# Turning new keys and memory keys and values on VectorE in 32x32 squares, with 128-byte rows in the stores

## The edit

The steps memturn and kturn leave the plan, and with them 52 transposes on TensorE and 20 copies on ScalarE. VectorE's `transpose` now writes the `tok` buffer straight from the channel-major copy in SBUF (`kst`, `kf`), turning each 32x32 square in its place; it does so when it comes to leave the next memkv step (or the last u step), and for keys just ahead of its copy of the same block of v. The squares stay on the partitions of their channels' block, so a row of 32 partitions holds 32-channel pieces, and SyncE puts each piece in its place in DRAM: four DMAs per buffer, one for each group of 32 partitions, in rows of 128 bytes (eight for the last key block, with the sample tokens). In SyncE's order the four stores of a memkv step stand in the next memkv step, behind that step's weight load and ahead of the next one's; those of a key block stand in the vturn step ahead of the store of v.

```diff
@@ outputs seen in squares
+    QUAD = 32
-    kp_out = new_fox_k_p.rearrange("l a (t p) h d -> p (l a t) (h d)", p=P)
-    mk_out = new_mem_k_p.rearrange("l a (t p) h d -> p (l a t) (h d)", p=P)
+    k_squares = new_fox_k_p.rearrange("l a (t r) h d -> r (l a t) (h d)", r=QUAD)
+    k_squares_s = ks_out.rearrange("(t r) c -> r t c", r=QUAD)
+    mem_squares = [m.rearrange("l a (t r) h d -> r (l a t) (h d)", r=QUAD) for m in (new_mem_k_p, new_mem_v_p)]
@@ the plan
             add("memkv", n, src=...)
-            if n:
-                add("memturn", n - 1, blocks=1, halves=1)
         add("u", g + 1, src=win[:, :, C_U + (g + 1) * P:C_U + (g + 2) * P])
-    add("memturn", 2 * MH - 1, blocks=1, halves=1)
...
         add("v", p, src=win[:, :, 2 * FW + p * P:2 * FW + (p + 1) * P])
-        add("kturn", p, halves=3)
         add("vturn", p, halves=3, hi=3)
@@ SyncE
+            def squares(n, y, lo, hi):
+                return tok[tok_buf(n)][quadrant(y), lo // 4:hi // 4, :].rearrange("p t (b r) -> p (t b) r", r=QUAD)
+
+            def store_memory(n):
+                if n % 2 == 0:
+                    emptied(sp, at["memkv", n, 0].b)
+                    sp.dma_start(mem_kt[:, n // 2, :], kst[0][:]).then_inc(kst_stored, 16)
+                sp.wait_ge(tok_full, n + 1)
+                for y in range(4):
+                    lo = n // 2 * P + QUAD * y
+                    sp.dma_start(mem_squares[n % 2][:, :, lo:lo + QUAD],
+                                 squares(n, y, 0, 4 * MT)).then_inc(tok_stored[tok_buf(n)], 16)
+
+            def store_keys(p, j):
+                n = tok_use("kturn", p, j)
+                sp.wait_ge(tok_full, n + 1)
+                count = 4 * min(3, QT - 3 * j)
+                for y in range(4):
+                    cs = slice(p * P + QUAD * y, p * P + QUAD * (y + 1))
+                    sp.dma_start(k_squares[:, 12 * j:12 * j + count, cs],
+                                 squares(n, y, 0, count)).then_inc(tok_stored[tok_buf(n)], 16)
+                    if j == 2:
+                        sp.dma_start(k_squares_s[:, :, cs], squares(n, y, 8, 12)).then_inc(tok_stored[tok_buf(n)], 16)
...
-                    if s.kind == "memturn" and s.i % 2 == 0:
-                        emptied(sp, at["memkv", s.i, 0].b)
-                        sp.dma_start(mem_kt[:, s.i // 2, :], kst[0][:]).then_inc(kst_stored, 16)
+                    if s.kind == "memkv" and s.i:
+                        store_memory(s.i - 1)
+                    if s.kind == "u" and s.i == BT - 1 and x == 5:
+                        store_memory(2 * MH - 1)
+                    if s.kind == "vturn":
+                        store_keys(s.i, x)
@@ TensorE: transposes of memturn and kturn gone
-                if s.kind == "memturn":
-                    emptied(pe, at["memkv", s.i, 0].b)
-                    for t in range(MT):
-                        last = nc.tensor.transpose(dst[:, t * P:(t + 1) * P], kst[s.i % 2][:, t * P:(t + 1) * P], ident[:])
...
@@ ScalarE: their copies gone
                 if s.kind == "memkv":
                     if s.i >= 2:
-                        finished(act, at["memturn", s.i - 2, 0].b)
+                        act.wait_ge(tok_full, s.i - 1)
...
-                elif s.kind in ("memturn", "kturn"):
-                    n = tok_use(s.kind, s.i, j)
-                    tok_free(act, s.kind, s.i, j, n)
-                    w = MT if s.kind == "memturn" else 3
-                    act.wait_ge(tok_full, n)
-                    nc.scalar.activation(tok[tok_buf(n)][:, 0:w, :], src[:, 0:w * P].rearrange("p (t c) -> p t c", c=P),
-                                         ACT.Copy).then_inc(tok_full, 1)
-                    act.wait_ge(tok_full, n + 1)
-                    act.sem_inc(free, 1)
@@ VectorE
+            def turned_squares(kind, i, j):
+                n = tok_use(kind, i, j)
+                tok_free(dve, kind, i, j, n)
+                emptied(dve, at["memkv", i, 0].b if kind == "memturn" else at["k", i, 0].b + j)
+                raw = kst[i % 2][:] if kind == "memturn" else kf[:, cols(j)]
+                w = MT if kind == "memturn" else 3
+                nc.vector.transpose(tok[tok_buf(n)][:, 0:w, :].rearrange("p t c -> p (t c)"), raw).then_inc(tok_full, 1)
...
+                elif s.kind == "memkv":
+                    if s.i:
+                        turned_squares("memturn", s.i - 1, 0)
+                elif s.kind == "u":
+                    if s.i == BT - 1 and j == 0:
+                        turned_squares("memturn", 2 * MH - 1, 0)
                 elif s.kind == "v":
+                    turned_squares("kturn", s.i, j)
                     finished(dve, b)
```

More of the change, by code:

```diff
@@ L543, in tok_buf, with tok_stores @@
             return n % NTOK if n < 2 * MH + 6 * BT else n % 2
+        def tok_stores(n):
+            if n < 2 * MH:
+                return 4
+            return (4, 4, 8, 1, 1, 2)[(n - 2 * MH) % 6] if n < 2 * MH + 6 * BT else 1
         tok_sent, tok_by, tok_by_pair = [], [0] * NTOK, []
@@ L551, in encoder_program @@
             tok_sent.append(tok_by[tok_buf(n)])
-            tok_by[tok_buf(n)] += 32 if 2 * MH <= n < 2 * MH + 6 * BT and n % 3 == (2 * MH + 2) % 3 else 16
+            tok_by[tok_buf(n)] += 16 * tok_stores(n)
         def tok_free(eng, kind, i, j, n):
@@ L561, in tok_free, with quadrant @@
                     eng.wait_ge(prod_stored[m], 16 * 3 * i)
+        def quadrant(y):
+            return slice(QUAD * y, QUAD * (y + 1))
         def load_weights(sp, c):
@@ L963, in _ @@
                         beside_sp(*what)
-                    if s.kind == "memturn" and s.i % 2 == 0:
-                        emptied(sp, at["memkv", s.i, 0].b)
-                        sp.dma_start(mem_kt[:, s.i // 2, :], kst[0][:]).then_inc(kst_stored, 16)
-                    if s.kind in ("memturn", "kturn", "vturn") or s.kind == "qm" and x % 2:
+                    if s.kind == "memkv" and s.i:
[4 more added lines that the diff above has]
+                        store_keys(s.i, x)
+                    if s.kind == "vturn" or s.kind == "qm" and x % 2:
                         j = x // 2 if s.kind == "qm" else x
@@ L972, in _ @@
                         cs = slice(s.i * P, (s.i + 1) * P)
-                        if s.kind == "memturn":
-                            cs = slice(s.i // 2 * P, (s.i // 2 + 1) * P)
-                            sp.dma_start((mv_out if s.i % 2 else mk_out)[:, :, cs], buf[:, 0:MT, :]).then_inc(stored, 16)
-                        elif s.kind == "qm":
+                        if s.kind == "qm":
                             sp.dma_start(mem_q[:, s.i, cols(j)], buf[:].rearrange("p t c -> p (t c)")).then_inc(stored, 16)
                         else:
-                            big, rest = (kp_out, ks_out) if s.kind == "kturn" else (vp_out, vs_out)
                             tiles = min(3, QT - 3 * j)
-                            sp.dma_start(big[:, 3 * j:3 * j + tiles, cs], buf[:, 0:tiles, :]).then_inc(stored, 16)
+                            sp.dma_start(vp_out[:, 3 * j:3 * j + tiles, cs], buf[:, 0:tiles, :]).then_inc(stored, 16)
                             if j == 2:
-                                sp.dma_start(rest[:, cs], buf[:, 2, :]).then_inc(stored, 16)
+                                sp.dma_start(vs_out[:, cs], buf[:, 2, :]).then_inc(stored, 16)
                     if s.kind == "br" and s.i == 0:
@@ L1663, in turned @@
                 dst = bank(b)
-                if s.kind == "memturn":
-                    emptied(pe, at["memkv", s.i, 0].b)
-                    for t in range(MT):
-                        last = nc.tensor.transpose(dst[:, t * P:(t + 1) * P], kst[s.i % 2][:, t * P:(t + 1) * P], ident[:])
[L1668 to L1677, removed]
+                emptied(pe, at["v", s.i, 0].b + x)
+                for t in range(3):
+                    last = nc.tensor.transpose(dst[:, t * P:(t + 1) * P], vf[:, (3 * x + t) * P:(3 * x + t + 1) * P], ident[:])
                 last.then_inc(blk_over, 1)
@@ L1686, in _ @@
                         product(s, x, ME, width=NMEM)
-                    elif s.kind in ("memturn", "kturn", "vturn"):
+                    elif s.kind == "vturn":
                         turned(s, x)
@@ L2733, in leave @@
                         dve.wait_ge(kst_stored, 16 * MH)
-                        finished(dve, at["memturn", 2 * MH - 1, 0].b)
                     elif j == 0:
```

## The computation

```python
def _in_proj(x, g, w_in, b_f):
    z = _rmsnorm(x, g) @ w_in
    q, k, v, f, u, qm, gates = jnp.split(z, _split_points(), axis=-1)
    ...
def _mem_kv(mem, g, w_mkv):                     # mem: (1, 256, 1024)
    kv = _rmsnorm(mem, g) @ w_mkv
    mk, mv = jnp.split(kv, 2, axis=-1)
    return (mk.reshape(B, M, MEM_HEADS, MEM_HEAD_DIM), mv.reshape(B, M, MEM_HEADS, MEM_HEAD_DIM))
...
def reference(...):                             # prompt: 1 x 1024 tokens, samples: 8 x 16 tokens
        q, k, v, logf, u, qm, gates = _in_proj(xp, g_attn[l], w_in[l], b_f[l])
        o_fox = _fox_prompt(q, k, v, logf)      # 8 heads x 64
        o_pool = _pool_mix(u_ext, 0, w_pool[l], s_pool[l])
        mk, mv = _mem_kv(mem_prompt, g_mem[l], w_mkv[l])
        o_mem = _mem_attend(qm, mk, mv)         # 4 heads x 128
        h = _merge(xp, o_fox, o_pool, o_mem, gates, w_br_fox[l], w_br_pool[l], w_br_mem[l], w_out[l])
        xp = _ffn(h, g_mlp[l], w_up[l], w_down[l])
        fk_p.append(k); fv_p.append(v); mk_p.append(mk); mv_p.append(mv)
        ...                                     # the same for the samples, with caches of 512 keys
    return (y_prompt, y_sample, new_fox_k_p, new_fox_v_p, new_fox_logf_p, new_pool_p, new_mem_k_p, new_mem_v_p,
            new_fox_k_s, new_fox_v_s, new_fox_logf_s, new_pool_s)
```

## Baseline

| | before |
|---|---|
| time, median of 3 | 1923.01 us (1922.92 to 1924.32) |
| the profiled execution | 1922.99 us, its span 1921.2 us |
| PE (TensorE matmul) busy | 1901.8 us, 99% |
| PEld (weight loads) busy | 1869.8 us, 97% |
| DVE (VectorE) busy | 1223.4 us, 64% |
| ACT (ScalarE) busy | 841.5 us, 44% |
| POOL (GpSimd) busy | 516.3 us, 27% |
| DMA | 202.40 MB in 243601 packets, 16750 of them under 512 B |
| TensorE clock granted | 0.9 or more of full speed in all 40 slices |

### Profiler output for the unedited kernel

How to read it: one execution, slowest core, us unless ns; L and a number is a source line. 1 busy time by engine, 2 the same in 40 slices (tenths; PEclk the granted TensorE clock), 3 DMA queues, 4 the chain that set the end, 5 groups by cost and what they waited for, 6 DMA issues and landing times. The chain is left out here.

```text
span 1921.2 us, 33099 instructions
## 1 busy us (share of the span) xinstructions
PE 1901.8 (99%) x12655; PEld 1869.8 (97%) x12655; DVE 1223.4 (64%) x2293; ACT 841.5 (44%) x1672; POOL 516.3 (27%) x547
## 2 busy tenths in 40 slices
PE   9999999999999999999999999999999999999998
PEld 8999999999999999999999999999999999999997
DVE  6685545454567665654334458687777977777765
ACT  7454434353556544442223333344444544444445
POOL 1004324250611133000000004276444433333320
PEclk9999999999999999999999999999999999999999
DMA  6451312213176543444233222333433433333323
GB/s 196 115 134 50 94 47 79 71 39 100 46 237 215 189 138 99 155 145 137 72 91 94 71 88 72 103 95 89 126 89 89 125 89 88 89 89 90 89 92 99
DMA packets 243601, 202.40 MB, mean 105 GB/s; under 512 B 16750, under 2 KB 217966, under 8 KB 243317
## 3 DMA queue, kind: packets, MB, share of 16 engines
q1 hardware_dynamic: 243445, 200.29, 34.6%
HBM read 166.62 MB, written 33.64 MB: 104 GB/s over the span
## 5 line engine op out<-in xcount | busy, mean ns | idle before, releaser
L1654 PE MATMUL ps<-act_hi,w_hi 128*128 128x384 f32 x1128 | 387.1, 343 | 0.5 <-DVE w_lo L597 0.2
L1654 PE MATMUL ps<-act_hi,w_lo 128*128 128x384 f32 x1128 | 378.3, 335 | 0.0
L1654 PE MATMUL ps<-act_lo,w_hi 128*128 128x384 f32 x1128 | 377.8, 335 | 0.0
L597 DVE TENSOR_TENSOR w_lo<-w_raw,w_hi 128x512 fp32r<-128x512 f32 (+1 forms) x200 | 197.9, 990 | 122.3 <-ACT w_hi L579 121.7
L1638 PE MATMUL ps<-ffs_hi,w_hi 128*128 128x288 f32 x832 | 246.1, 296 | 1.0 <-DVE h L2646 0.6
L1638 PE MATMUL ps<-ffs_hi,w_lo 128*128 128x288 f32 x832 | 245.5, 295 | 0.0
L1638 PE MATMUL ps<-ffs_lo,w_hi 128*128 128x288 f32 x832 | 245.2, 295 | 0.0
L1623 PE MATMUL ps<-bp_hi,pw_hi 128*128 128x288 f32 x784 | 231.8, 296 | 0.2 <-DVE pw_lo L2601 0.2
L1623 PE MATMUL ps<-bp_lo,pw_hi 128*128 128x288 f32 x784 | 231.5, 295 | 0.0
L1623 PE MATMUL ps<-bp_hi,pw_lo 128*128 128x288 f32 x784 | 231.4, 295 | 0.0
L579 ACT ACTIVATE w_hi<-w_raw 128x512 fp32r<-128x512 f32 (+1 forms) x200 | 152.6, 763 | 163.8 <-PE ps L1638 119.5
(11 more groups left out here) (356 smaller groups left out, 4193.0 us busy)
## 6 DMA issues: line engine op xcount, KB each, us to landing
w_raw<-in_w_down_dram SPq DMA_DIRECT2D x112, 256.0 KB, 3.3
pair_raw<-in_w_up_dram SPq DMA_DIRECT2D x28, 1024.0 KB, 5.5
w_raw<-in_w_in_dram SPq DMA_DIRECT2D x44, 512.0 KB, 4.4
merged<-prod SPq DMA_DIRECT2D x48, 192.0 KB, 2.0
prev<-merged SPq DMA_DIRECT2D x48, 192.0 KB, 3.7
foxs_vraw<-in_cache_fox_v_dram SPq DMA_DIRECT2D x8, 1024.0 KB, 5.9
foxs_kraw<-in_cache_fox_k_dram SPq DMA_DIRECT2D x7, 1024.0 KB, 5.5
x_in<-in_x_prompt_dram SPq DMA_DIRECT2D x8, 512.0 KB, 4.5
```

The costliest lines, as they stand in the source:

```text
L597: nc.vector.tensor_tensor(W[c % 2][1][:, 0:kt, :], w_raw[c % 2][:, 0:kt, :], W[c % 2][0][:, 0:kt, :].bitcast(F32), ALU.subtract).then_inc( ...
L1654: last = nc.tensor.matmul(bank(b)[:, 0:width], W[k][a][:, t, :], moving[z][:, t, j * width:(j + 1) * width], start=(t == 0 and n == 0), st ...
```

## Forecast, written ahead of the run

The prediction took TensorE, busy for 99% of the span, to bound the kernel. Its terms, -6.4 for the keys, +3.8 and -0.6 for the memory stage, gave -3.2 us: 1919.8 us, with 1916.3 to 1924.3 holding it 8 times in 10.

## Timing with the edit

The edit cost 0.6% of the run time.

| | before | after |
|---|---|---|
| time, median | 1923.01 us | 1933.20 us (1931.70 to 1938.89, 6 runs) |
| the profiled execution, its span | 1922.99, 1921.2 us | 1933.38, 1931.7 us |
| ratio to the kernel before | 1 | 1.006, 95% interval 1.0051 to 1.007 |
| PE, DVE, ACT busy | 1901.8, 1223.4, 841.5 us | 1896.7, 1231.9, 832.6 us |
| packets, of them under 512 B | 243601, 16750 | 264721, 44526 |

A forecast was written before the change was run, and what follows sets the result against it.

The forecast's parts named there:

- the next weights have over 10 us of slack for the longer row of stores: Head pairs, key stores: the longer row of stores was to delay no weight load, having over 10 us of slack.
- The turn step: Head pairs, first transposes to gate product: v transposes start at once, saving 1.6 us a pair, 6.4 us for four.
- The memory stage: Load for the second u step goes out 3.4 us later, behind four stores; u starts 3.8 us later.
- 0.6 us comes back: Memory stage: the memory transposes behind the late u step's point give back about 0.6 us.
- The 0.4 us that the prediction added for small packets ahead of the load: Memory stage: small packets ahead of the second u step's load add some 0.4 us to its delay.
- The way to a slower kernel: Issues and 128-byte packets cost twice: memory stage loses 8 us, each pair 1 us of gain; about 1927.5 us, slower 0.12.

## Looking back

### Why the prediction was wrong

The prediction was 1919.8 us, with a range of 1916.3 to 1924.3; the kernel took 1933.20 us, against 1923.01 before. The loss is 10.2 us where a gain of 3.2 was forecast, and 1933.20 lies 8.9 us above the range.

**The main cause: more DMAs in SyncE's in-order queue, and a buffer that is reused behind the last of them.** Each buffer of turned keys is now stored by four DMAs of 32 partitions instead of one, and SyncE needs mostly 0.43 to 0.49 us to issue each. In the first head pair the last store is issued at 170.32 us instead of 161.50 us; 3.55 us of that come from a delay in the memory stage, the rest from the longer row of stores. The sigmoid gates are written on the same SBUF bytes as the store buffers, so ScalarE holds the first gate eviction of each pair (its copy of the first gate block out of PSUM) until the last store has landed: 5.68, 3.97, 3.80 and about 3.7 us, 17.1 us in the four pairs. ScalarE's part of the attention step stands behind that eviction; VectorE and then TensorE wait. TensorE idles 13.0 us in four waits, none of which existed before. Two runs show it from both sides. With the same stores in the same number only issued earlier, beside the products of v, those waits fell to 0.7 us and the kernel took 1918.73 us, 14.5 us less. The kernel before, changed in nothing but that each key store was made as four DMAs, took 1941.05 us instead of 1922.94, with 12.2 us of the same waits. The first pair's hold is 1.7 us longer than the next one's, and one single issue took 2.14 us there, 1.7 us over the median; why it did stays open.

**The failed step: "the next weights have over 10 us of slack for the longer row of stores".** The prediction saw that SyncE's row of stores gets longer, and asked only which load stands behind it. The loads had that slack: no wait of TensorE for weights appears in the four head pairs. But the stores themselves are waited for, because they free a buffer. The trace of the kernel before could not show that wait, since its stores were in time: the gate eviction at 164.82 us was held by none. The source shows it, in the addresses of `gate0` and `tok` and in the semaphore wait ahead of the gate. What was left out is short work: for each thing that the change makes late (here all stores of a pair), list every wait on its semaphore, and put the new end beside the old start of the waiter. Here the last store was issued at 161.50 us; 12 more issues of 0.47 us put it at about 167.1, some 2 us to land at about 169, and the eviction at 164.82 is then held for about 4 us. The kernel before with its key stores split shows just that: last issue at 166.81, eviction held for 3.83 us.

**Ledger of the measured 10.5 us between the two profiled spans.** 3.55 us in the memory stage; -1.83 us in each of four pairs for the shorter turn step (TensorE's transposes up to the gate product), -7.3 us; 13.0 us of TensorE waiting for the attention chain; 2.3 us of lower clock in the first pair (1.73 x 0.50 + 2.00 x 0.50 + 2.00 x 0.24 over the stretch 174 to 180). That is 11.5 us, against 11.6 us measured at the samples' first cached keys; TensorE's waits for GpSimd's `fox_p` in the pairs (1.0 us against 0.2) are not in it, so it closes to about 1 us only. About 1 us comes back: the kernel before waits 1.0 us for the first cached keys, the one after does not.

**The turn step: right, a little under.** Forecast 1.6 us a pair and 6.4 us in all; measured 1.83 and 7.3. TensorE no longer waits for ScalarE's three evictions, and the v transposes start at once. With the key stores issued earlier all of it was kept: that kernel is behind by 3.44 us at the first turn step and ahead by 4.2 us at the end.

**The memory stage: the mechanism was right, and the sum came out close by luck, as two errors nearly cancel.** Forecast: the load of the second u step goes out at 76.4, u starts 3.8 us late, 0.6 us comes back, so 3.2 us. Measured: the load at 76.22, u at 82.73 instead of 80.28, 2.45 us late, and 3.55 us late at the first turn step. The load goes out 3.2 us later than before. 1.8 us of that is the first store's wait for VectorE's transpose (issued at 74.35 instead of 72.57), 1.4 us the three more issues. It then took 4.1 us from issue to ScalarE instead of 4.9. The 0.4 us that the prediction added for small packets ahead of the load had no row behind it, and the runs show none of it: with rows of 512 bytes the load took 4.06 us instead of 4.14. What was left out is the clock: after a wait of 3.31 us it was granted at 0.85 from 82 to 84 us, at 0.50 from 84 to 86 and at 0.80 from 86 to 88, which costs about 1.6 us by the same working as above (1.27 x 0.15 + 2.00 x 0.50 + 2.00 x 0.20). With the memory stores put off behind the u step's load, that load went out at 71.92, the step began at 79.13, the clock in that stretch was 1.00, and the kernel, with its key stores early as well, took 1914.22 us, 4.5 us less than with early key stores alone.

**The way to a slower kernel was named for a wrong reason.** The prediction gave 1927.5 us in case the issues and the 128-byte packets cost twice what it took (its own terms, -6.4 + 4 + 8 - 0.6, add up to 1928.0). Neither did: the median issue of a key store took 0.47 us, as assumed. With the same DMAs writing 512-byte rows, which leaves the 32x32 squares in wrong places, the kernel took 1932.91 us against 1933.20, and a store of 48 KB landed in 2.4 us instead of 2.7.

The Trainium skill, DMA: Bandwidth & Descriptors, Specifications, states that transfers want at least 512 bytes for full rate, and in its section Rules for kernel authors that many small transfers should be made one, as under 64 KB they are mostly overhead, and that two transfers to disjoint halves of the partitions are better made as one. The second and third agree with what this kernel shows: the 12 full key stores of 128 or 192 KB became 48 of 32 or 48 KB, the four of the sample keys 16 of 16 KB, and splitting alone cost the kernel before 18 us. The first can hardly be seen in the time, where 128 and 512 bytes differ by 0.3 us, though ScalarE's holds were 1.9 us shorter with 512.

**VectorE was no obstacle in the head pairs.** Its transpose of 384 columns took 0.57 us and fell, in two blocks of three, in idle time ahead of the copy of v. With the key stores issued earlier it was all still there, and the kernel was 4.2 us faster than the one before. In the memory stage VectorE mattered through the queue: 1.8 us of the late load is SyncE waiting for its transpose.

### What to carry to other kernels

Price a DMA that is cut into pieces by the queue that issues it: here mostly 0.43 to 0.49 us for each piece of 16 to 48 KB, on a queue that works in order, so n more pieces move everything behind them by at least n times that. Then ask of every store which wait hangs on its end; where a buffer's bytes are reused, the last store can be on the path even if nothing reads its result. If the pieces can't be fewer, issue them in the step in which their data is ready and no early load stands behind them: the same change then went from 10 us slower to 8.7 us faster.

### What the runs showed of the hardware

- A wait of TensorE can cost more than its own length. After 4.64 us of idling for the attention chain the granted clock was 0.50, 1.2 GHz, from 174 to 178 us; after 3.31 us in the memory stage it was 0.50 from 84 to 86 us. Three waits of 2.6 to 2.95 us in pairs 2 to 4 of the same kernel left it at 1.00, while in the kernel before with split key stores waits of 2.65 and 2.75 us were followed by 0.78 to 0.88 and one of 2.81 us by 1.00. The Trainium skill, TensorE: Matmul & The Clock Gate, section What's actually happening, has the clock lowered when TensorE has not been busy, to half rate; the traces agree with the two levels. When a wait of this length costs the clock was not the same in each pair, and the runs of the changed kernel spread over 7 us (mean granted clock 0.993 to 0.998) where those of the kernel before beside them spread over 1.4 us.
- VectorE's transpose of 128x384 float32 in 32x32 squares, SBUF to SBUF, took 0.57 us, as long as a copy of the same size out of PSUM (0.56); 128x256 took 0.41 to 0.44.
- Issuing a store cost SyncE about the same for 16 KB as for 48 KB (0.45 to 0.47 and 0.43 to 0.49 us), and for rows of 128 bytes as for rows of 512 (0.42 to 0.48). Single issues took far longer, up to 2.14 us of the 48 key stores in the changed kernel, with a median of 0.47.
